# Gate rows through DRAM: 64-byte rows and a reordering copy on GpSimd in place of a four-byte scatter

## Chip, cores and metric

One Trainium2 chip, eight cores. Each core computes one of the eight batch elements, with its own copy of all weights, and no data passes between cores. The metric is the device time of the slowest core, in microseconds.

## What is computed

One layer of a diffusion backbone. For the change it matters how the gates enter:

```
mod_lat = silu(c) @ w_ada + b_ada                    # (B, 6 * 2048)
sh_m, sc_m, g_m, sh_f, sc_f, g_f = split(mod_lat, 6)
hx  = rmsnorm(x, norm_mix) * (1 + sc_m) + sh_m
mix = concat(pool_mixer(hx @ w_in), attention(hx @ w_in, ctx)) @ w_out
x   = x + g_m * mix                                  # g_m: one number per channel
hf  = rmsnorm(x, norm_ffn) * (1 + sc_f) + sh_f
x   = x + g_f * ((silu(hf @ w_gate) * (hf @ w_up)) @ w_down)
out = rmsnorm(x, final_norm)
```

There are 2048 tokens and 2048 channels per batch element, 8 query heads of 128 and an FFN width of 5632.

## The kernel before

The kernel runs three stages: the modulated input projection with the norms and rotations of q and k; attention with the pooling mixer filled in between; then, twice for 1024 tokens each, the output projection, the FFN and the final norm. An object of class `Sched` records each instruction by hand on one of five engine queues. It works out waits from the keys that an operation reads and writes, and every queue runs strictly in program order: a wait holds up all that stands behind it on its engine. Nearly all tensors are byte ranges of one SBUF tensor, `arena`, so the profile shows most operands as "arena".

Attention is 32 units (four blocks of 512 queries by eight heads) of nine steps. `attention_step` emits the score matmuls (L689) and the Exp on ScalarE (L692), a piece of the pooling mixer in some steps (L664 to L676), the value matmuls (L703), and at the end of a unit a reciprocal (L709) and a scaling (L710) on VectorE, with a transpose later (L718, L720).

In this stage four of the six modulation vectors are computed too, on VectorE instead of TensorE. `wt_load` brings blocks of 1 MB of transposed `w_ada` over the SP queue into three buffers; `wt_sum` multiplies a block by silu(c), held in all partitions, and sums along the row (L632). Five blocks are done in every two units, 64 in all. Block 16q+b leaves channels 128b to 128b+127 of vector q in column 16q+b of `modf`, one channel per partition. After 16 blocks L638 adds the bias. For q = 0 and q = 3, the gates g_m and g_f, the channels must lie along the free dimension in every partition, because L819 multiplies them into tiles of tokens. So L642 writes the 128x16 columns to the DRAM tensor `grow` in channel order, and L643 reads the 2048 numbers back to all 128 partitions of `GB[:, 0]` or `GB[:, 1]`. Both are issued by GpSimd; they are the only work that it has in attention. `GB[:, 2]` holds the final norm's weights, loaded over SP at the start of attention (L781).

Behind the second gate in GpSimd's order stand the weight loads of the last stage (`ring3_load`, first `wo`), and behind the last weight block in SP's order the eight loads of x (`x1_load`); both need buffers that attention frees step by step. All DMAs are recorded by `Sched.dma`, so their line is L111; the profile tells them apart by tensor names.

Of the kernel before, what the change touches and what calls it, by code (L numbers as in the profile page):

```python
# [9 lines left out]
F32 = mybir.dt.float32  # L10
# [6 lines left out]
D = 2048  # L17
# [166 lines left out]
def build_program():  # L184
    nc = bass.Bass("TRN2", target_bir_lowering=False)

    def din(name, shape):
        return nc.dram_tensor(name, list(shape), F32, kind="ExternalInput").ap()
# [9 lines left out]
    fn_d = din("fn", [D])  # L198
# [6 lines left out]
    rope_d = din("rope", [128, 2, 16, 64])  # L205
    pfix_d = din("pfix", [128, 4, 2, 8])
    crow_d = din("crow", [D])
    grow_d = nc.dram_tensor("grow", [2, D], F32, kind="Internal").ap()
    out_d = nc.dram_tensor("out", [T, D], F32, kind="ExternalOutput").ap()

    s = Sched()
    with contextlib.ExitStack() as st:
# [4 lines left out]
        def buf(off, shape, dt):  # L217
            return Buf(arena, ARENA_W, off, shape, dt)

        def bank(b):  # L220
            return P[b // 2][:, (b % 2) * 512:(b % 2) * 512 + 512]

        def bank_bf(b, n):
            return bank(b).bitcast(BF16)[:, 0:n * 128].rearrange("p (a b) -> p a b", a=n)

        def ps(b):
            return ("ps", b)
# [5 lines left out]
        GB = buf(O_GB, [128, 3, D], F32)  # L233
# [206 lines left out]
        for c in range(4):  # L440
            for piece in wada_mods(4 + c, ascale[c], 7):
                piece()
            for a in range(2):
                s.op("dve", lambda e, a=a, c=c: e.scalar_tensor_tensor(out=ABv[:, a, 4 * c:4 * c + 4], in0=modsb[:, 16 + 4 * c:20 + 4 * c, a], scalar=1.0, in1=vecs[:, 4 * c:4 * c + 4],
                                                                       op0=ALU.add, op1=ALU.mult),
                     reads=[("mod", 4 + c), "vecs"], writes=[("AB%d" % a, c)])
# [179 lines left out]
        def wt_load(blk):  # L626
            if blk < 64:
                s.dma("sp", wt[blk % 3].ap, wadat_d[blk], "g_wt%d" % (blk % 3), writes=[wt[blk % 3].k()])

        def wt_sum(blk):  # L630
            w_ = wt[blk % 3]
            s.op("dve", lambda e: e.scalar_tensor_tensor(out=w_.ap, in0=w_.ap, scalar=1.0, in1=crow.ap, op0=ALU.mult, op1=ALU.mult, accum_out=modf[:, blk:blk + 1]),  # L632
                 reads=[w_.k(), crow.k()], writes=[w_.k(), ("mf", blk)])
            wt_load(blk + 3)
            if blk % 16 == 15:
                q = blk // 16
                mv = modf[:, 16 * q:16 * q + 16]
                s.op("dve", lambda e: e.tensor_tensor(out=mv, in0=mv, in1=bcol[:, 32 + 16 * q:48 + 16 * q], op=ALU.add),  # L638
                     reads=[("mf", i) for i in range(16 * q, 16 * q + 16)] + ["bcol"], writes=[("mfp", q)])
                if q in (0, 3):  # L640
                    gi = q // 3
                    s.dma("pool", grow_d[gi].rearrange("(b p) -> p b", p=128), mv, "g_gr", reads=[("mfp", q)], writes=[("grow", gi)], slow=True)  # L642
                    s.dma("pool", GB.ap[:, gi, :], grow_d[gi].partition_broadcast(128), "g_gb", reads=[("grow", gi)], writes=[GB.k(gi)])  # L643

        def pool_pieces(idx):
            g, i = idx // 4, idx % 4
# [67 lines left out]
        def emit_ot(u):  # L714
            i, h = units[u]
            ob = osb[u % 2]
            pT = bank_bf(7, 4)
            s.op("pe", [lambda e, qb=qb: e.transpose(out=pT[:, qb, :], in_=ob.ap[:, qb * 128:(qb + 1) * 128], identity=ident) for qb in range(4)],  # L718
                 reads=[ob.k(), "ident"], writes=[ps(7)])
            s.op("dve", lambda e: e.tensor_copy(out=QT.ap[:, h, i * 512:(i + 1) * 512], in_=bank(7).bitcast(BF16)[:, 0:512]), reads=[ps(7)], writes=[QT.k(h, (i * 512, (i + 1) * 512))])  # L720
# [9 lines left out]
        def attention_step():  # L730
            si = at_si["i"]
            at_si["i"] += 1
            if si + 1 < len(steps):
                emit_qk(si + 1)
            if si in fill:
                fill[si]()
            if si >= 1:
                emit_pv(si - 1)
            if si >= 9 and si < len(steps) and steps[si][1] == 4:
                emit_ot(steps[si][0] - 1)  # L740
            if 0 <= si < len(steps) and steps[si][1] in ((2, 4, 7) if steps[si][0] % 2 else (2, 4)) and wn["i"] < 64:
                wt_sum(wn["i"])
                wn["i"] += 1
# [34 lines left out]
            if n >= NI:  # L778
                attention_step()

        s.dma("sp", GB.ap[:, 2, :], fn_d.partition_broadcast(128), "g_sm0", writes=[GB.k(2)])  # L781
        while at_si["i"] <= len(steps):
            attention_step()
        emit_ot(31)
        s.op("dve", lambda e: e.scalar_tensor_tensor(out=ABv[:, 2, :], in0=modf[:, 32:48], scalar=1.0, in1=vecs[:, 16:32], op0=ALU.add, op1=ALU.mult),
             reads=[("mfp", 2), "vecs"], writes=["AB2"])

# [107 lines left out]
        for p in range(2):  # L895
# [17 lines left out]
            for q in range(4):  # L913
# [18 lines left out]
                for n in range(4):  # L932
                    slot = ring3_take()
                    w3 = slot.ap.rearrange("p (k c) -> p k c", k=11)
                    for t in range(8):
                        s.op("pe", [lambda e, fl=fl, t=t, w3=w3: e.matmul(bank(t), lhsT=actT.ap[:, fl, t * 128:(t + 1) * 128], rhs=w3[:, fl, :], start=(fl == 0), stop=(fl == 10))  # L936
                                    for fl in range(11)],
                             reads=[slot.k(), actT.k(None, (t * 128, (t + 1) * 128))], writes=[ps(t)])
                        evac_residual(t, t, n, 1, q == 3)
                    ring3_load()  # L940
            for t in range(8):
                rs = rstd_of(t)
                s.op("dve", lambda e, t=t, rs=rs: e.scalar_tensor_tensor(out=x1.ap[:, t, :], in0=x1.ap[:, t, :], scalar=rs, in1=GB.ap[:, 2, :], op0=ALU.mult, op1=ALU.mult),  # L943
                     reads=[x1.k(t), ("rs3", t), GB.k(2)], writes=[x1.k(t)])
# [98 lines left out]
```

How the kernel before makes its waits and increments, by code:

```python
                def body(e):  # L126
                    for item in self.prog[engname]:
                        if item[0] == "wait":
                            e.wait_ge(sems[item[1]], item[2])
                        else:
                            _, fns, semk, inc = item
                            ins = None
                            for f in fns:
                                ins = f(e)
                            ins.then_inc(sems[semk], inc)
```

## Time and profile before

| | us |
|---|---|
| runs, median of 3 | 2949.62 |
| runs, lowest and highest | 2948.25, 3105.07 |
| the profiled execution | 2945.67 |
| its span on the slowest core (core 7) | 2944.1 |
| TensorE busy on that core | 2745.3 (93%) |
| VectorE / ScalarE / GpSimd busy | 1060.2 / 724.0 / 149.9 |

The span runs from the first to the last instruction of the profiled core. The profile is of one execution, and its times within the span are microseconds from its start. Attention lies between about 420 and 780 us.

### The profile page before, as it was taken

The page shows a single profiled execution, that of the slowest core. Times are in us where ns is not written, and L with a number is a line of the kernel's source. Part 1 is how long each engine was busy: PE and PEld are TensorE (multiplying, and loading weights), DVE is VectorE, ACT ScalarE, POOL GpSimd, SP SyncE. Part 2 cuts the span into 40 slices and gives each one's busy share as a digit, 9 for nine tenths or more (in the row PEclk, how much of TensorE's full clock was granted, in tenths as well). Part 3 has the DMA queues.
Part 4 walks back from the last instruction along what each step waited for, and adds up shares of the span by engine and source line. Part 5 has one row for each costly group of instructions (what it writes and reads, how often), then busy time and mean ns, then how long its engine had stood idle before and what let it go on. Part 6 is the DMA issues. An engine that isn't in the chain of part 4 may idle for free.

```text
span 2944.1 us, 39881 instructions; the slowest of 8 cores (2930.6 to 2944.1 us)
## 1 busy us (share of the span) xinstructions
PE 2745.3 (93%) x15444; PEld 1351.3 (46%) x15444; DVE 1060.2 (36%) x1689; ACT 724.0 (25%) x1235; POOL 149.9 (5%) x275
## 2 busy tenths in 40 slices
PE   3799988898998999999999999699999999999995
PEld 2444446665544444444444444244444444444442
DVE  2337666775332133124124116341142142133136
ACT  3313677787524000000000012142000000000012
POOL 1002320000000000000000000000000000000000
PEclk7799999999999999999999999799999999999998
DMA  9881137877433444443444444843444443443443
GB/s 220 212 159 29 30 104 216 272 259 182 119 71 58 78 82 75 74 88 63 77 81 76 75 83 88 252 72 54 76 79 72 75 90 67 77 80 71 74 86 134
DMA packets 40170, 311.29 MB, mean 106 GB/s; under 512 B 5168, under 2 KB 5424, under 8 KB 5680
## 3 DMA queue, kind: packets, MB, share of 16 engines
q0 software_dynamic: 25008, 205.71, 37.2%
q1 hardware_dynamic: 14976, 103.02, 11.0%
q8 instruction: 126, 2.06, 0.3%
q14 instruction: 60, 0.49, 0.1%
HBM read 475.58 MB, written 16.79 MB: 167 GB/s over the span
## 4 chain that ended last, share of the span: by engine, by line
PE 86%; DMA 6%; DVE 3%; issue 2%; ACT 2%; POOL 0%; DVEq 0%; another core or an unknown queue 0%; SPq 0%; ACTq 0%; POOLq 0%
PE ps L883 41%; PE ps L936 21%; PE ps L407 9%; PE ps L839 5%; PE ps L703 4%; PE ps L689 4%; DMA out<-arena 2%; DMA arena<-wada 1%; DMA arena<-x 1%; DMA arena<-wadat 1%; ACT arena L361 1%; DVE arena L632 1%; DVE arena L943 1%; DVE arena L710 1%; DMA arena<-wo 1%
## 5 line engine op out<-in xcount | busy, mean ns | idle before, releaser
L883 PE MATMUL ps<-arena 128*128 128x512 bf16 x5632 | 1224.1, 380 | 12.3 <-ACT arena L871 4.4
L883 PEld LDWEIGHTS ps<-arena 128*128 128x128 bf16 x5632 | 552.2, 98 | 682.1 <-issue 22.9
L936 PE MATMUL ps<-arena 128*128 128x512 bf16 x2816 | 609.1, 379 | 0.0
L888 DVE TENSOR_TENSOR arena<-ps,arena 128x512 bf16<-128x512 f32 x176 | 121.8, 692 | 1093.1 <-PE ps L883 1084.7
L887 ACT ACTIVATE arena<-ps 128x512 f32<-128x512 f32 x176 | 105.0, 597 | 1546.6 <-PE ps L883 1546.6
L936 PEld LDWEIGHTS ps<-arena 128*128 128x128 bf16 x2816 | 275.7, 98 | 332.1
L819 DVE TENSOR_TENSOR arena<-ps,arena 128x512 f32<-128x512 f32 x320 | 221.2, 691 | 322.9 <-PE ps L936 233.2
L407 PE MATMUL ps<-arena 128*128 128x512 bf16 x1312 | 302.7, 389 | 5.8 <-DVE arena L393 5.8
L692 ACT ACTIVATE arena<-ps 128x1024 bf16<-128x1024 f32 x288 | 276.9, 1022 | 75.5 <-PE ps L689 67.0
L839 PE MATMUL ps<-arena 128*128 128x512 bf16 x1024 | 233.0, 391 | 31.3 <-DVE arena L819 27.0
L820 DVE TENSOR_TENSOR arena<-arena 128x512 f32<-128x512 f32 x320 | 221.7, 693 | 71.5 <-DMA arena<-x 38.6
L703 PE MATMUL ps<-arena 128*128 128x129 bf16 x2304 | 181.4, 222 | 29.4 <-DVE arena L710 18.3
L703 PEld LDWEIGHTS ps<-arena 128*128 128x128 bf16 x2304 | 154.7, 99 | 98.0 <-issue 43.4
L407 PEld LDWEIGHTS ps<-arena 128*128 128x128 bf16 x1312 | 128.4, 100 | 155.0 <-issue 21.8
L689 PE MATMUL ps<-arena 128*128 128x512 bf16 x576 | 176.7, 389 | 5.3 <-ACT arena L692 5.2
L839 PEld LDWEIGHTS ps<-arena 128*128 128x128 bf16 x1024 | 101.5, 100 | 162.2 <-issue 48.7
L822 ACT ACTIVATE arena<-arena 128x512 f32<-128x512 f32 x128 | 80.8, 631 | 296.4 <-DVE arena L820 291.0
L632 DVE SCALAR_TENSOR_TENSOR arena<-arena 128x2048 f32<-128x2048 f32 x64 | 146.0, 2283 | 15.7 <-DMA arena<-wadat 15.6
L111 POOL DMA_DIRECT2D arena<-wgu x88 | 46.5, 529 | 1281.5 <-PE ps L883 984.3
L376 PE MATMUL ps<-arena 128*128 128x128 bf16 x288 | 27.6, 281 | 61.9 <-DVE arena L364 40.0
L376 PEld LDWEIGHTS ps<-arena 128*128 128x128 bf16 x288 | 26.0, 131 | 64.8 <-issue 64.1
L578 ACT ACTIVATE arena<-ps,arena 128x128 f32<-128x128 f32 x164 | 47.9, 369 | 17.4 <-DVE arena L577 16.1
(84 smaller groups left out, 954.0 us busy)
## 6 DMA issues: line engine op xcount, KB each, us to landing
arena<-wgu POOLq DMA_DIRECT2D x88, 1024.0 KB, 8.4
arena<-wadat SPq DMA_DIRECT2D x64, 1024.0 KB, 6.3
arena<-wd POOLq DMA_DIRECT2D x32, 1408.0 KB, 9.8
arena<-x POOLq DMA_DIRECT2D x16, 1024.0 KB, 17.8
arena<-wada POOLq DMA_DIRECT2D x8, 2048.0 KB, 31.0
arena<-x SPq DMA_DIRECT2D x16, 1024.0 KB, 9.6
arena<-wo POOLq DMA_DIRECT2D x16, 1024.0 KB, 9.0
out<-arena SPq DMA_DIRECT2D x16, 1024.0 KB, 6.9
```

The lines of the kernel that those rows point to most:

```text
L407: s.op("pe", [lambda e, kc=kc: e.matmul(bank(b), lhsT=src.ap[:, kc, t * 128:(t + 1) * 128], rhs=slot.ap[:, kc, :], start=(kc == 0), stop=( ...
L632: s.op("dve", lambda e: e.scalar_tensor_tensor(out=w_.ap, in0=w_.ap, scalar=1.0, in1=crow.ap, op0=ALU.mult, op1=ALU.mult, accum_out=modf[: ...
L689: s.op("pe", [lambda e, c=c: e.matmul(P[pp][:, c * 512:(c + 1) * 512], lhsT=kT.ap[:, h // 4, (2 * pr + c) * 128:(2 * pr + c + 1) * 128], r ...
L692: s.op("act", lambda e: e.activation(out=E[si % 4].ap, in_=P[pp][:], func=AF.Exp), reads=[ps(2 * pp), ps(2 * pp + 1)], writes=[E[si % 4].k()])
L703: fns.append(lambda e, c=c, ch=ch, qb=qb: e.matmul(bank(4 + qb // 2)[:, (qb % 2) * 129:(qb % 2) * 129 + 129], lhsT=Eb.ap[:, c * 512 + qb * ...
L819: s.op("dve", lambda e: e.tensor_tensor(out=tb.ap, in0=bank(b), in1=GB.ap[:, gidx, cr[0]:cr[1]], op=ALU.mult), reads=[ps(b), GB.k(gidx, cr ...
L820: s.op("dve", lambda e: e.tensor_tensor(out=xs, in0=tb.ap, in1=xs, op=ALU.add), reads=[tb.k(), x1.k(t, cr)], writes=[x1.k(t, cr)])
L839: s.op("pe", [lambda e, kc=kc, t=t, tr=tr: e.matmul(bank(t), lhsT=cat_ap(kh * 8 + kc, *tr), rhs=w3[:, kc, :], start=(kh == 0 and kc == 0), ...
L883: s.op("pe", [lambda e, kc=kc, g_=g_, b=b: e.matmul(bank(b), lhsT=w4[:, g_, kc, :], rhs=cat_ap(kc, *cr), start=(kc == 0), stop=(kc == 15)) ...
L887: s.op("act", lambda e: e.activation(out=sgb.ap, in_=bank(gb_), func=AF.Silu), reads=[ps(gb_)], writes=[sgb.k()])
L888: s.op("dve", lambda e: e.tensor_tensor(out=actT.ap[:, fl, ar[0]:ar[1]], in0=bank(ub_), in1=sgb.ap, op=ALU.mult), reads=[ps(ub_), sgb.k()] ...
L936: s.op("pe", [lambda e, fl=fl, t=t, w3=w3: e.matmul(bank(t), lhsT=actT.ap[:, fl, t * 128:(t + 1) * 128], rhs=w3[:, fl, :], start=(fl == 0) ...
```

## The change

Three edits. `grow` becomes a tensor of 2 x 128 x 16, and the gate columns are written to it as they lie, one row of 16 numbers (64 bytes) per partition. The read back to all partitions goes to `GB[:, 2]` and keeps that order (channel 128b+p at place 16p+b); a new GpSimd copy puts the numbers into channel order in `GB[:, 0]` or `GB[:, 1]`, reading with a step of 16 elements and writing in sequence. Since `GB[:, 2]` is now in use during attention, the load of the final norm's weights moves on SP from the start of attention to behind it in program order, just ahead of the x loads; it waits for the second copy.

```diff
@@ -205,7 +205,7 @@
-    grow_d = nc.dram_tensor("grow", [2, D], F32, kind="Internal").ap()
+    grow_d = nc.dram_tensor("grow", [2, 128, 16], F32, kind="Internal").ap()
@@ -639,8 +639,10 @@
                 if q in (0, 3):
                     gi = q // 3
-                    s.dma("pool", grow_d[gi].rearrange("(b p) -> p b", p=128), mv, "g_gr", reads=[("mfp", q)], writes=[("grow", gi)], slow=True)
-                    s.dma("pool", GB.ap[:, gi, :], grow_d[gi].partition_broadcast(128), "g_gb", reads=[("grow", gi)], writes=[GB.k(gi)])
+                    s.dma("pool", grow_d[gi], mv, "g_gr", reads=[("mfp", q)], writes=[("grow", gi)])
+                    s.dma("pool", GB.ap[:, 2, :], grow_d[gi].rearrange("p b -> (p b)").partition_broadcast(128), "g_gb", reads=[("grow", gi)], writes=[GB.k(2)])
+                    s.op("pool", lambda e: e.tensor_copy(out=GB.ap[:, gi, :].rearrange("q (b p) -> q b p", b=16), in_=GB.ap[:, 2, :].rearrange("q (p b) -> q b p", b=16)),
+                         reads=[GB.k(2)], writes=[GB.k(gi)])
@@ -778,10 +780,10 @@
-        s.dma("sp", GB.ap[:, 2, :], fn_d.partition_broadcast(128), "g_sm0", writes=[GB.k(2)])
         while at_si["i"] <= len(steps):
             attention_step()
         emit_ot(31)
+        s.dma("sp", GB.ap[:, 2, :], fn_d.partition_broadcast(128), "g_sm0", writes=[GB.k(2)])
```

## Rows read from the trace of the kernel before

**Rows 1.** The page's head, its busy time of engines, and core 1's span.

```profile
span 2944.1 us, 39881 instructions; the slowest of 8 cores (2930.6 to 2944.1 us)
PE 2745.3 (93%) x15444; PEld 1351.3 (46%) x15444; DVE 1060.2 (36%) x1689; ACT 724.0 (25%) x1235; POOL 149.9 (5%) x275
...
core 1: 2931.7 us, clock 0.966
```

**Rows 2.** Busy time in stretches of 10 us, with granted clock, DMA share, GB/s.

```profile
core 7: us, PE busy (x) PEld busy (x) DVE busy (x) ACT busy (x) POOL busy (x), PEclk, DMA share, GB/s
480.00:490.00 10.00, 9.60 (x107) 6.93 (x107) 8.94 (x11) 8.86 (x10) 0.00 (x0) 1.00 0.60 214
500.00:510.00 10.00, 6.67 (x74) 4.80 (x74) 3.41 (x5) 4.51 (x5) 0.00 (x0) 1.00 0.26 10
...
720.00:730.00 10.00, 0.00 (x0) 0.00 (x0) 0.00 (x0) 0.93 (x2) 0.15 (x1) 0.76 1.00 79
730.00:740.00 10.00, 9.60 (x79) 6.73 (x80) 1.59 (x4) 5.91 (x7) 1.46 (x3) 0.72 1.01 277
```

**Rows 3.** GpSimd in time: start, duration, instruction, [idle before it, releaser].

```profile
729.85 0.55 POOL L111 DMA_DIRECT2D arena<-grow  x1 [23.67 <-DMA grow<-arena]
```

**Rows 4.** VectorE: waits from 494 to 545, L632 in all, one in time.

```profile
DVE arena L632 <- DMA arena<-wadat: 15.6, 3, 10.1
...
L632 DVE SCALAR_TENSOR_TENSOR arena<-arena 128x2048 f32<-128x2048 f32 x64 | 146.0, 2283 | 15.7 <-DMA arena<-wadat 15.6
...
531.73 2.29 DVE L632 SCALAR_TENSOR_TENSOR arena<-arena 128x2048 f32<-128x2048 f32 x1 [1.96 <-DMA arena<-wadat]
```

**Rows 5.** TensorE in time, at the end of the second hole.

```profile
730.40 0.72 PE L703 MATMUL ps<-arena 128*128 128x129 bf16 x5 [10.45 <-issue]
```

**Rows 6.** DMA issues of the whole run: count, size each, median us to landing.

```profile
arena<-fn SPq DMA_DIRECT2D x1, 1024.0 KB, 9.8
...
arena<-cmat POOLq DMA_DIRECT2D x1, 32.0 KB, 4.1
...
grow<-arena POOLq DMA_DIRECT2D x2, 8.0 KB, 24.3
```

**Rows 7.** VectorE in time on core 7: the reciprocal that ends a unit.

```profile
499.13 0.18 DVE L709 RECIPROCAL arena<-ps 128x4 f32<-128x4 f32 x1 [1.62 <-PE ps L703]
...
534.84 0.18 DVE L709 RECIPROCAL arena<-ps 128x4 f32<-128x4 f32 x1
...
555.06 0.18 DVE L709 RECIPROCAL arena<-ps 128x4 f32<-128x4 f32 x1 [1.95 <-PE ps L703]
...
716.73 0.18 DVE L709 RECIPROCAL arena<-ps 128x4 f32<-128x4 f32 x1 [2.76 <-PE ps L703]
...
749.48 0.18 DVE L709 RECIPROCAL arena<-ps 128x4 f32<-128x4 f32 x1 [2.50 <-PE ps L703]
...
769.18 0.18 DVE L709 RECIPROCAL arena<-ps 128x4 f32<-128x4 f32 x1 [2.23 <-PE ps L703]
```

**Rows 8.** The same view on core 1.

```profile
716.58 0.18 DVE L709 RECIPROCAL arena<-ps 128x4 f32<-128x4 f32 x1 [2.50 <-PE ps L703]
...
739.38 0.18 DVE L709 RECIPROCAL arena<-ps 128x4 f32<-128x4 f32 x1 [2.50 <-PE ps L703]
```

**Rows 9.** GpSimd's groups of instructions: busy us, mean ns, idle before.

```profile
L542 POOL TENSOR_TENSOR arena<-arena 128x128 f32<-128x128 f32 x48 | 20.7, 432 | 59.4 <-DVE arena L596 59.3
```

**Rows 10.** GpSimd and VectorE in time, before attention, on core 7.

```profile
249.26 0.43 DVE L603 TENSOR_TENSOR arena<-arena 128x256 bf16<-128x256 f32 x1
...
264.07 0.43 POOL L544 TENSOR_TENSOR arena<-arena 128x128 f32<-128x128 f32 x1 [1.52 <-DVE arena L599]
264.11 0.67 DVE L603 TENSOR_TENSOR arena<-arena 128x256 bf16<-128x256 f32 x1
```

**Rows 11.** SP, TensorE and VectorE in time, from attention to the next stage.

```profile
704.25 76.79 SPq L111 DMA_DIRECT2D arena<-x  x8
...
779.85 20.45 PE L839 MATMUL ps<-arena 128*128 128x512 bf16 x94
...
796.53 0.69 DVE L820 TENSOR_TENSOR arena<-arena 128x512 f32<-128x512 f32 x1 [0.17 <-DVE arena L819]
```

## The prediction

> **What bounds the kernel now.** I read the cores first: their spans run from 2930.6 to 2944.1 us, and the slowest, core 7, is the one profiled; core 1 ends 12.4 us before it [rows 1]. The page gives TensorE (PE) 93% of the span [rows 1], so a change off the PE can only pay where the PE stands still. The next view is therefore the table by stretches around the two gate transfers. In ordinary attention the PE is busy 9.60 of 10 us; after the first transfer it is busy 6.67, and between 720 and 730, after the second, 0.00. The clock granted to it falls as well once it has stood, to 0.72 [rows 2].
>
> The third view is GpSimd's (POOL) order of time. Each gate is written to DRAM and read back, and the read back waits for the write: 23.67 us before 729.85, the second of two such rows; the first is alike, after 494 [rows 3]. Both holes lie inside these waits. In the first, VectorE (DVE) waits three times for the weight blocks of L632, 15.6 us in all, which is every wait of that kind in the run [rows 4], while the DMA engines moved 10 GB/s where they had moved 214 [rows 2]. In the second the PE stands for 10.45 us with a releaser called "issue" (nothing that the profile shows), and goes on at 730.40, about when the write has landed [rows 5]. The write carries 8 KB, takes 24.3 us to land [rows 6], and is made of 2048 four-byte elements. I take their number to be the cause of both holes; no row isolates this.
>
> What the holes cost is read from the pace of attention. Each of its 32 units ends with one L709, so two units across a hole stand against two undisturbed ones. First hole: 534.84 - 499.13 = 35.71 against 555.06 - 534.84 = 20.22, so 15.5 us. Second: 749.48 - 716.73 = 32.75 against 769.18 - 749.48 = 19.70, so 13.0 us. Sum 28.5 [rows 7]. On core 1 the second hole takes only 739.38 - 716.58 = 22.80 [rows 8], so 3.1 us. If its first is as long as core 7's, its span without holes is 2931.7 - 18.6 = 2913.1, and core 7's 2944.1 - 28.5 = 2915.6: cores 12.4 us apart come within 3 us. So the holes cost the span about one to one, and largely set which core is slowest.
>
> **The change part by part.** *The write* becomes 128 rows of 64 bytes. The nearest row is the smaller cmat load, 128 rows by the same queue, which landed in 4.1 us; the other bound is that nothing improves, 24.3 us [rows 6]. In proportion to elements it would be 24.3 / 2048 x 128 = 1.5 us. I take **4**. It then holds little up, so both holes go: **-15.5 and -13.0**, bounds from nothing to all of 28.5.
>
> *The read back* has the same bytes as before (1 MB to all partitions), now into slot 2 of GB. At gate 0 it still runs beside the weight blocks. Its bounds are the final-norm load, a transfer of the same shape inside the same stream, which landed in 9.8 us [rows 6] and is followed by no wait of L632, so 0; and the 1.96 us that L632 waits behind the read back now [rows 4]. **+1**.
>
> *The copy* on GpSimd (128x2048 f32, read with a step of 64 bytes) has no row. Bounds are VectorE's own pass over 128x2048 f32, 2.28 us [rows 4], and GpSimd's products of 128x128 at a mean of 432 ns [rows 9], times 16 = 6.9 us. I take **6**, near the GpSimd row. Does VectorE stand meanwhile? The L544 product ran from 264.07 to 264.50; the L603 that started at 264.11 took 0.67 us instead of the 0.43 of the L603 at 249.26, as if it had begun when L544 ended [rows 10]. L603 reads two operands from SBUF, and so does L632, which comes five times in two units, about every 4 us. At gate 0 the next L632 should wait for the copy, less up to 4 - 2.3 = 1.7 us of other VectorE work in between: 5 us of VectorE. Since 15.6 us of VectorE waits went with 15.5 us of attention, most of that reaches the PE: **+4** (0 to 7). At gate 1 no L632 is left, and VectorE's other work in attention has at most one operand in SBUF: **0**.
>
> The Trainium skill, SBUF — State Buffer, section "Who interferes with whom", states this as a lock: a VectorE instruction with two SBUF inputs and a GpSimd instruction that reads SBUF exclude each other, and the second to start is blocked fully. The L603 pair agrees (0.67 against 0.43 us) [rows 10]. The skill's GPSIMD Engine Reference, section "Performance pitfalls for Q7 kernels", charges about 2.9 cycles per element for reads whose step exceeds 8 bytes; at that page's 1.2 GHz this is an estimate of 2048 x 2.9 / 1.2 = 4.9 us, by which my +4 would be +3.
>
> *New waits.* The copy waits on GpSimd for the read back, and behind it at gate 1 stand the first two loads of wo. On SP the final-norm load moves past the weight blocks to just ahead of the next stage's eight x loads and waits for the second copy; those eight stand behind it. They start at 704.25 now, when the last weight block is done [rows 11]. That moment becomes 704.3 - 15.5 + 5 = 693.8. Issue (0.5), write (4), issue (0.5), read back (10, after final-norm's 9.8), copy (6): wo and x are released at about 715. Attention, which ends at 780 now, would end at 780 - 28.5 + 5 = 756, and the first x is needed at 796.5 - 23.5 = 773 [rows 11]. At 214 GB/s [rows 2] the two wo loads, sharing evenly with SP's, are in after 4 MB or 20 us: 735, 21 us early. All seven loads that find their buffers free (final-norm, two wo, four x) take 34 us: 749, 24 us early. Both delays lie under attention and cost **0**; beyond some 20 us more they would show. Taking the final-norm load out of the early stream gains nothing, since no wait stood behind it there.
>
> *Sum.* -15.5 - 13.0 + 1 + 4 = -23.5 on core 7. Core 1 starts from 2913.1 and pays the same 5, so the slowest core ends near 2921. The profiled execution took 2945.67 for its span of 2944.1; it becomes 2922.2. The median of the runs, 2949.62, lies 4 us above it, and I carry that over: **2926 us**.
>
> **Rivals.**
> 1. *Only the first hole closes.* The PE's "issue" wait has another cause, for instance the x loads that SP starts at 704.25 [rows 11]. For it: no releaser is named. Against it: from 730 to 740 x, wo and the read back filled the DMA engines (share 1.01) and the PE ran 9.60 of 10 [rows 2]. Time: 2926 + 13 = 2939.
> 2. *The copy costs nothing*, being short or lying in VectorE's gaps. For it: VectorE has about a tenth of idle time (8.94 of 10 busy [rows 2]). Against it: the stretched L603. Time: 2949.6 - 28.5 + 1 = 2922.
> 3. *The change doesn't do what it says*: the write takes its 24 us whatever its elements are. For it: nothing else of 8 KB is written in the trace. Against it: cmat's 4.1 us. Time: 2949.6 + 4 = 2954.
> 4. *Slower: a slow strided copy that holds L632 out.* At gate 0 it costs its own length, so the 28.5 us are spent when it lasts some 28 us, 14 ns per element against 3.4 by rows 9's mean; from 27 us on, wo is late at gate 1 too. At 40 us: gate 0 gives 40 - 15.5 = +24.5; gate 1 has wo 34 us later against 21 of slack, +13 - 13 = 0. Time: 2949.6 + 24.5 + 1 = 2975. Against it: six times the price of GpSimd's products.
>
> **How the numbers follow.** Forecast 0.63, rival 1 0.14, rival 2 0.13, rival 3 0.06, rival 4 0.04. The forecast's own range is 2918 to 2933: a copy cost of 0 to 7, a read back of 0 to 2, and the 4 us by which runs and profile differ. With rivals 1 and 2 the range is 2917 to 2940, which leaves out about 0.12. Two per cent, about what a measurement of this kernel can tell from no change, is 59 us; both holes together are 28.5, and the copy of rival 4 would have to last over 55 us. So within 2%: 0.96, faster 0.01, slower 0.03.
>
> **What the profile after would show.** The write lands within 5 us, twice. L709 keeps 10 to 10.3 us per unit, but for one or two units at gate 0 that are some 5 us longer in sum, with one L632 held or stretched beside the copy. No PE "issue" wait of 10 us stands late in attention, and the clock stays at 1.00 there. The copy lasts 5 to 7 us, the wo loads are issued some 20 us after the last weight block, and the eight spans lie closer together. I am wrong if the copy exceeds 15 us, if the PE still stands for 10 us late in attention, or if the first matmul of L839 waits for wo.

## The result, and the profile after

The changed kernel takes 2921.78 us in the median (2920.70 to 2923.30); its ratio to the kernel before is 0.9908, with a 95% interval from 0.9884 to 0.9932. Measured again, it is 0.9922 (0.9895 to 0.9949). So it is faster by 0.8 to 0.9%: little, but clear of no change. The profiled execution goes from 2945.67 to 2920.70 us. In some executions below, some cores ran a stretch at a lower granted clock than the others; attention is then compared on the cores that are named.

First the cores of the changed kernel (span, mean granted clock):

```profile
core 1: 2917.1 us, clock 0.970
...
core 3: 2919.2 us, clock 0.969
...
core 7: 2916.2 us, clock 0.971
```

Core 7 falls from 2944.1 to 2916.2, by 27.9 us; core 1 only from 2931.7 to 2917.1, by 14.6 [rows 1]. The spread over eight cores shrinks from 13.5 to 9.1 us, and another core, 3, is now the slowest and the one profiled. Next the stretches around the two gates on core 3 ([rows 2] show core 7; busy us of PE, PEld, DVE, ACT, POOL; granted clock; DMA share; GB/s):

```profile
500.00:510.00 10.00, 9.50 (x103) 6.87 (x101) 9.18 (x11) 8.20 (x10) 4.37 (x1) 0.92 0.96 324
510.00:520.00 10.00, 9.66 (x108) 6.86 (x107) 8.59 (x11) 8.64 (x10) 0.00 (x0) 0.99 0.88 282
690.00:700.00 10.00, 9.90 (x122) 7.47 (x120) 2.68 (x5) 8.62 (x11) 2.38 (x3) 1.00 0.27 108
720.00:730.00 10.00, 9.66 (x100) 6.53 (x100) 2.72 (x5) 8.86 (x10) 0.00 (x0) 1.00 0.98 281
```

Where the PE had 6.67 and 0.00 busy us of 10 [rows 2], it now has 9.50 to 9.90, and the DMA engines move 324 GB/s in the slot in which they had moved 10. Both holes are closed. GpSimd's order of time on that core (start, duration, [idle before, releaser]) shows the new transfers and copies:

```profile
490.79 0.60 POOL L111 DMA_DIRECT2D grow<-arena  x1 [86.32 <-DVE arena L638]
496.71 0.53 POOL L111 DMA_DIRECT2D arena<-grow  x1 [5.31 <-PE ps L676]
505.25 4.37 POOL L644 COPY arena<-arena 128x2048 f32<-128x2048 f32 x1 [8.01 <-DMA arena<-grow]
689.84 0.55 POOL L111 DMA_DIRECT2D grow<-arena  x1 [180.22 <-DVE arena L638]
692.13 0.53 POOL L111 DMA_DIRECT2D arena<-grow  x1 [1.75 <-ACT arena L694]
698.54 3.69 POOL L644 COPY arena<-arena 128x2048 f32<-128x2048 f32 x1 [5.87 <-DMA arena<-grow]
702.16 1.06 POOL L111 DMA_DIRECT2D arena<-wo  x2
```

GpSimd waits 5.3 and 1.75 us for the write where it had waited 23.7 [rows 3]; the copy takes 3.69 us undisturbed. On core 7, whose two holes were the longest in sum, the ends of units on VectorE now read:

```profile
499.23 0.18 DVE L711 RECIPROCAL arena<-ps 128x4 f32<-128x4 f32 x1 [1.62 <-PE ps L705]
...
519.39 0.18 DVE L711 RECIPROCAL arena<-ps 128x4 f32<-128x4 f32 x1 [0.34 <-PE ps L705]
...
539.61 0.18 DVE L711 RECIPROCAL arena<-ps 128x4 f32<-128x4 f32 x1 [1.95 <-PE ps L705]
...
681.26 0.18 DVE L711 RECIPROCAL arena<-ps 128x4 f32<-128x4 f32 x1 [1.62 <-PE ps L705]
...
701.01 0.18 DVE L711 RECIPROCAL arena<-ps 128x4 f32<-128x4 f32 x1 [2.50 <-PE ps L705]
...
720.76 0.18 DVE L711 RECIPROCAL arena<-ps 128x4 f32<-128x4 f32 x1 [2.50 <-PE ps L705]
```

The two units of gate 0 take 20.16 us where they took 35.71, against 20.22 for the two that follow, now and before [rows 7]. At gate 1 two units take 19.75 us, and the next two 19.75. From the first to the last of these reciprocals core 7's attention lasts 311.15 us instead of 339.98: 28.8 us less, all 28.5 of the holes and no charge for the copy or the read back. Core 3's attention is 4.2 us longer than core 7's; 0.9 of that stands at gate 0 and the rest in units away from both gates.

### The profile page after: what moved, and what is told of

Its sections match the earlier page's. It is cut to its first block, busy times and chain, and to the rows that moved or that the text cites. A ratio compares the mean times of both kernels' runs of the same rounds, so it can differ in the third digit from the quotient of the medians.

```text
span 2919.2 us, 39886 instructions; the slowest of 8 cores (2910.1 to 2919.2 us)
## 1 busy us (share of the span) xinstructions
PE 2740.0 (94%) x15444; PEld 1348.1 (46%) x15444; DVE 1061.0 (36%) x1689; ACT 724.4 (25%) x1235; POOL 156.4 (5%) x277
## 3 DMA queue, kind: packets, MB, share of 16 engines
q1 hardware_dynamic: 14976, 103.02, 10.5%
## 4 chain that ended last, share of the span: by engine, by line
PE 88%; DMA 5%; DVE 3%; ACT 2%; issue 1%; POOL 0%; DVEq 0%; another core or an unknown queue 0%; SPq 0%; ACTq 0%; POOLq 0%
PE ps L885 41%; PE ps L938 21%; PE ps L407 9%; PE ps L841 6%; PE ps L705 4%; PE ps L691 4%; DMA out<-arena 2%; DMA arena<-wada 1%; DMA arena<-x 1%; ACT arena L361 1%; DVE arena L632 1%; DVE arena L945 1%; DVE arena L712 1%; DMA arena<-wgu 1%; DMA arena<-wo 1%
## 5 line engine op out<-in xcount | busy, mean ns | idle before, releaser
L705 PE MATMUL ps<-arena 128*128 128x129 bf16 x2304 | 180.7, 222 | 12.9 <-DVE arena L712 12.2
L632 DVE SCALAR_TENSOR_TENSOR arena<-arena 128x2048 f32<-128x2048 f32 x64 | 147.6, 2308 | 0.0
L376 PEld LDWEIGHTS ps<-arena 128*128 128x128 bf16 x288 | 23.5, 122 | 65.7 <-issue 64.8
```

The source lines that it names most:

```text
L705: fns.append(lambda e, c=c, ch=ch, qb=qb: e.matmul(bank(4 + qb // 2)[:, (qb % 2) * 129:(qb % 2) * 129 + 129], lhsT=Eb.ap[:, c * 512 + qb * ...
```

## The experiments

Theory T: the 2048 elements of the write are the cause of both holes. Rival R: the second hole came from the x loads, which the change also moved. Then two theories about the copy: P, that VectorE's wait for it reaches the PE, as the prediction charged; and S, that VectorE's slack takes it. The yardstick is the length of attention between its first and last reciprocal: 332.3 to 343.0 us over the eight cores before, 311.1 to 315.3 after. A ratio is that of a kernel's time to the time of the kernel before, run beside it.

**x loads back ahead of the copy.**

```diff
-        s.dma("sp", GB.ap[:, 2, :], fn_d.partition_broadcast(128), "g_sm0", writes=[GB.k(2)])
...
         for t in range(8):
             x1_load(0, t)
+        s.dma("sp", GB.ap[:, 2, :], fn_d.partition_broadcast(128), "g_sm0", writes=[GB.k(2)])
```

> The changed kernel with one thing undone: the eight x loads stand again directly behind the last weight block on SP, and the final-norm load stands behind them, so the x loads no longer wait for the second copy. Theory T (both holes come from the number of elements of the write, wherever the x loads are): 2922 us as the changed kernel, within 3; no wait of 5 us or more of the PE in the last 60 us of attention; x loads issued at about 690 instead of 702. Rival R (the second hole came from the x loads being under way while the gate was written, and closed because the change put them behind the copy): the PE stands again for some 10 us and two units take 32 instead of 19.7 us: 2922 + 13 = 2935 us.

Measured: ratio 0.9924 (0.9877 to 0.9972). SP, GpSimd and VectorE in time on core 2:

```profile
685.65 65.45 SPq L111 DMA_DIRECT2D arena<-x  x8
...
686.39 0.55 POOL L111 DMA_DIRECT2D grow<-arena  x1 [176.46 <-DVE arena L638]
695.25 0.54 POOL L111 DMA_DIRECT2D arena<-grow  x1 [8.31 <-ACT arena L694]
...
687.88 0.18 DVE L711 RECIPROCAL arena<-ps 128x4 f32<-128x4 f32 x1 [1.35 <-PE ps L705]
...
707.62 0.18 DVE L711 RECIPROCAL arena<-ps 128x4 f32<-128x4 f32 x1 [2.44 <-PE ps L705]
```

The x loads start before the second gate's write, as they did before the change. The write is slowed by them (8.3 us of waiting against 1.75), but the two units take 19.74 us: no hole. Attention lasts 311.1 or 311.2 us on cores 2 to 7. R falls. Moving the x loads neither closed the hole nor gained anything else.

**Only the write put back.**

```diff
-    grow_d = nc.dram_tensor("grow", [2, 128, 16], F32, kind="Internal").ap()
+    grow_d = nc.dram_tensor("grow", [2, D], F32, kind="Internal").ap()
...
-                    s.dma("pool", grow_d[gi], mv, "g_gr", reads=[("mfp", q)], writes=[("grow", gi)])
+                    s.dma("pool", grow_d[gi].rearrange("(b p) -> p b", p=128), mv, "g_gr", reads=[("mfp", q)], writes=[("grow", gi)], slow=True)
...
+                    s.op("pool", lambda e: e.tensor_copy(out=GB.ap[:, gi, :], in_=GB.ap[:, 2, :]),
```

> The changed kernel with only the write put back: 2048 four-byte elements into channel order, read back to slot 2 and copied without reordering; final-norm and x loads still wait for the second copy. T: the write lands in about 24 us again, both holes are back, and the time is that of the kernel before, 2948 to 2952 us. R: the write is as slow, but with the x loads behind the copy the second hole stays closed: 2922 + 15.5 = 2937 us. If the write's element count is not the cause of anything (rival 3 turned round): 2922 us.

Measured: ratio 0.9998 (0.9959 to 1.0036), as before the change. VectorE and GpSimd in time on core 2:

```profile
495.35 0.18 DVE L711 RECIPROCAL arena<-ps 128x4 f32<-128x4 f32 x1 [1.62 <-PE ps L705]
...
533.15 0.18 DVE L711 RECIPROCAL arena<-ps 128x4 f32<-128x4 f32 x1
...
704.78 0.18 DVE L711 RECIPROCAL arena<-ps 128x4 f32<-128x4 f32 x1 [1.35 <-PE ps L705]
...
735.03 0.18 DVE L711 RECIPROCAL arena<-ps 128x4 f32<-128x4 f32 x1 [2.44 <-PE ps L705]
...
722.68 0.55 POOL L111 DMA_DIRECT2D arena<-grow  x1 [18.19 <-DMA grow<-arena]
729.06 1.90 POOL L644 COPY arena<-arena 128x2048 f32<-128x2048 f32 x1 [5.83 <-DMA arena<-grow]
```

Both holes return, 37.80 - 20.2 = 17.6 us and 30.25 - 19.75 = 10.5 us on this core, the second with no x load in flight. On cores 0 to 5 attention lasts 333.6 to 339.6 us. The write alone makes the holes: T holds. The copy without reordering takes 1.90 us instead of 3.69.

**The same write from SP's queue.**

```diff
-                    s.dma("pool", grow_d[gi].rearrange("(b p) -> p b", p=128), mv, "g_gr", reads=[("mfp", q)], writes=[("grow", gi)], slow=True)
+                    s.dma("sp", grow_d[gi].rearrange("(b p) -> p b", p=128), mv, "g_gr", reads=[("mfp", q)], writes=[("grow", gi)], slow=True)
```

> The kernel before with its four-byte write issued by SP instead of GpSimd, all else as it was; behind it on SP stand weight blocks and x loads. T (the elements hold the DMA engines, whoever issues them): the write takes about 20 us or more again and both holes stay, 2945 to 2960 us. If the holes come from GpSimd's way of making descriptors: the write lands in a few us and the time falls to about 2922.

Measured, in the kernel before: ratio 1.002 (0.9998 to 1.0043). DMA issues (count, KB, median us to landing) and VectorE's wait around gate 0:

```profile
grow<-arena SPq DMA_DIRECT2D x2, 8.0 KB, 19.1
...
DVE arena L632 <- DMA arena<-wadat: 15.6, 4, 8.9
```

It lands in 19.1 us instead of 24.3, and VectorE again waits 15.6 us for weight blocks; attention lasts 335.3 to 338.9 us. The holes don't hang on who issues the write.

**Fewer, larger elements.** Two kernels between: 512 elements of 16 bytes, below, and 1024 of 8 in the same way, with 8 for 4 pieces. The copy then goes by quarters or eighths.

```diff
-    grow_d = nc.dram_tensor("grow", [2, 128, 16], F32, kind="Internal").ap()
+    grow_d = nc.dram_tensor("grow", [2, 4, 128, 4], F32, kind="Internal").ap()
...
-                    s.dma("pool", grow_d[gi], mv, "g_gr", reads=[("mfp", q)], writes=[("grow", gi)])
+                    s.dma("pool", grow_d[gi].rearrange("a p b -> p a b"), mv.rearrange("p (a b) -> p a b", a=4), "g_gr", reads=[("mfp", q)], writes=[("grow", gi)], slow=True)
```

> The changed kernel with the write cut into 512 elements of 16 bytes (four per partition), read back the same way and reordered by four copies of a quarter each. T with a price per element (24.3 us for 2048, so 12 ns each): the write lands in about 6 to 8 us; the holes, which at 2048 elements cost 15.5 and 13, shrink to about nothing, since the buffers of weight blocks and the PE's own lead cover some us: 2922 to 2926 us. If a write pays by its bytes or by being a write to DRAM, this kernel can't differ from the changed one by more than its four smaller copies: 2922 us.

> The same with 1024 elements of 8 bytes (eight per partition) and eight copies of an eighth. T: the write lands in some 12 to 14 us, half of the 24.3; holes of less than half the old ones, since a fixed cover of some us is taken off each: 2926 to 2936 us. If the holes only come with elements below 8 bytes: 2922 us.

Measured: ratios 0.9918 (0.9891 to 0.9945) and 0.9933 (0.9910 to 0.9956). DMA issues around gate 0 and then gate 1, first for 512 elements (core 0), then for 1024 (core 6):

```profile
grow<-arena POOLq DMA_DIRECT2D x1, 8.0 KB, 7.3
...
grow<-arena POOLq DMA_DIRECT2D x1, 8.0 KB, 2.8
```

```profile
grow<-arena POOLq DMA_DIRECT2D x1, 8.0 KB, 10.5
...
grow<-arena POOLq DMA_DIRECT2D x1, 8.0 KB, 7.5
```

| elements | landing at gate 0 / gate 1, us | L632's waits for weight blocks at gate 0, us | hole at gate 0 / gate 1, us |
|---|---|---|---|
| 128 (the change) | 5.2 to 7.0 / 1.7 | 0 to 1.4 | 0 to 0.9 / 0 |
| 512 | 6.9 to 10.2 / 2.5 to 4.3 | 1.7 to 4.0 | 0.4 to 4.1 / 0 |
| 1024 | 8.2 to 12.9 / 4.0 to 7.5 | 3.5 to 7.1 | 3.6 to 6.8 / 0 to 0.5 |
| 2048 (before) | 24.2 / 24.3 (core 7) | 7.8 to 17.3 | 14 to 16 / 3 to 13 |

(Over the cores; holes against attention of 311.1 us without any. At gate 0 they contain what L632 was held by the copies, 1.7 us at most for 128 and 1.4 for 512 elements, and what a lower clock costs after the PE has stood. On one core of a second profile of the change, below, the copy alone cost 6.2 us.) The 1024 elements landed sooner than the 12 to 14 us expected. Landings, waits and holes grow with the number of elements at equal bytes, but not in proportion. Cover of some us is taken off, as expected; and at gate 1, where no weight block is due, 1024 elements cost at most 0.5 us and 2048 up to 13 us. Fewer elements are larger elements here: no run tells their number from their size.

**Sixteen short writes.**

```diff
-                    s.dma("pool", grow_d[gi].rearrange("(b p) -> p b", p=128), mv, "g_gr", reads=[("mfp", q)], writes=[("grow", gi)], slow=True)
+                    for b_ in range(16):
+                        s.dma("pool", grow_d[gi, b_ * 128:(b_ + 1) * 128].unsqueeze(1), mv[:, b_:b_ + 1], "g_gr%d" % b_, reads=[("mfp", q)], writes=[("grow", gi, b_)], slow=True)
```

> The kernel before with its 2048 four-byte elements sent as 16 writes of one column each (128 elements, each write with its own semaphore) instead of one write; the read back waits for all 16. It tells two ways apart in which the elements could hold the others up. Theory B (a long run of elements of one transfer is what the weight blocks and the program loads wait behind; between short transfers the DMA engines take others in turn): the holes shrink to a few us in sum, the time goes to 2925 to 2932 us. Theory E (the engines' time for 2048 elements is the cost, however they are grouped): both holes stay, 2945 to 2952 us; with each of the 16 paying a fixed part as well, GpSimd is busy for some 9 us and the last write lands 25 us or more after the first is issued.

Measured, in the kernel before: ratio 1.0057 (1.0034 to 1.0080), slower. GpSimd's order of time and VectorE's wait around gate 0 on core 0:

```profile
490.60 8.57 POOL L111 DMA_DIRECT2D grow<-arena  x16 [85.82 <-DVE arena L638]
534.11 0.54 POOL L111 DMA_DIRECT2D arena<-grow  x1 [34.93 <-issue]
...
DVE arena L632 <- DMA arena<-wadat: 28.4, 6, 12.9
```

The same elements in short transfers hold everything up longer: VectorE waits 28.4 us for weight blocks on this core (20.7 to 28.4 over the cores, against 7.8 to 17.3 before), and attention lasts 346.2 to 359.8 us. Theory B, a long run of one transfer that others must wait behind, falls. E's holes stay, and are longer than it said; that each transfer adds a part of its own is argued, not shown.

**The price of the copy.** Without it (the read back goes straight to the gate's slot, first diff; this kernel leaves the reordering out, and its final-norm load stands at the start of attention as before the change), and with it two times (second diff) and four times:

```diff
-                    s.dma("pool", GB.ap[:, 2, :], grow_d[gi].rearrange("p b -> (p b)").partition_broadcast(128), "g_gb", reads=[("grow", gi)], writes=[GB.k(2)])
-                    s.op("pool", lambda e: e.tensor_copy(out=GB.ap[:, gi, :].rearrange("q (b p) -> q b p", b=16), in_=GB.ap[:, 2, :].rearrange("q (p b) -> q b p", b=16)),
-                         reads=[GB.k(2)], writes=[GB.k(gi)])
+                    s.dma("pool", GB.ap[:, gi, :], grow_d[gi].rearrange("p b -> (p b)").partition_broadcast(128), "g_gb", reads=[("grow", gi)], writes=[GB.k(gi)])
```

```diff
                     s.op("pool", lambda e: e.tensor_copy(out=GB.ap[:, gi, :].rearrange("q (b p) -> q b p", b=16), in_=GB.ap[:, 2, :].rearrange("q (p b) -> q b p", b=16)),
                          reads=[GB.k(2)], writes=[GB.k(gi)])
+                    s.op("pool", lambda e: e.tensor_copy(out=GB.ap[:, gi, :].rearrange("q (b p) -> q b p", b=16), in_=GB.ap[:, 2, :].rearrange("q (p b) -> q b p", b=16)),
+                         reads=[GB.k(2)], writes=[GB.k(gi)])
```

> The changed kernel without the copy: the 64-byte rows are read back straight into the slots of the gates, so the gates multiply the wrong channels (the reordering is left out), and the final-norm load is back at the start of attention. Theory P (the step of the prediction: a VectorE wait at gate 0 reaches the PE): 4 us less than the changed kernel, 2918 us. Theory S (VectorE has enough slack in attention to take a wait of a few us): the same as the changed kernel, 2922 us within 2.

> The changed kernel with the copy made four times in a row at each gate, some 15 us of GpSimd instead of 3.7. P: VectorE's L632 is held for most of it at gate 0, some 10 to 13 us less the gaps between copies, and the PE loses that: 2930 to 2934 us. S: L632 gets in between the copies and VectorE makes up for the rest: 2922 to 2926 us. At gate 1 wo and x are issued 11 us later, which both theories take as hidden (20 us of slack); if it isn't, the first matmul of the output projection waits for wo.

> The changed kernel with the copy made twice at each gate. One copy holds L632 for 1.7 us and costs the attention nothing; four hold it for 7.4 us in four pieces and cost 7.0 us of attention. Two should hold it for about 1.7 + 3.2 = 4.9 us. Theory S2 (VectorE has a fixed slack of 2 us or so and passes on the rest): attention 2.5 to 4 us longer than with one copy, 2924 to 2926 us. Theory S3 (VectorE makes up for any hold that is over within a unit, and only longer rows of them count): no more than 1 us, 2922 to 2923 us.

Measured: without the copy 0.9893 (0.9832 to 0.9954), twice 0.9946 (0.9926 to 0.9966), four times 0.9932 (0.9890 to 0.9975). The intervals overlap; the length of attention is sharper: 311.1 to 311.2 us without the copy on all cores; with one 311.1 (core 7 above), and in a second profile of the changed kernel 311.1 to 311.2 on seven cores and 317.3 on core 7; 314.8 to 315.3 with two (317.3 on core 6); 318.0 to 318.2 with four (cores 0 to 3, 6 and 7). GpSimd and VectorE in time with four copies on core 2:

```profile
505.67 5.26 POOL L644 COPY arena<-arena 128x2048 f32<-128x2048 f32 x1 [6.31 <-DMA arena<-grow]
511.05 5.59 POOL L646 COPY arena<-arena 128x2048 f32<-128x2048 f32 x1
...
509.10 3.98 DVE L632 SCALAR_TENSOR_TENSOR arena<-arena 128x2048 f32<-128x2048 f32 x1
513.35 5.44 DVE L632 SCALAR_TENSOR_TENSOR arena<-arena 128x2048 f32<-128x2048 f32 x1
521.18 3.26 DVE L632 SCALAR_TENSOR_TENSOR arena<-arena 128x2048 f32<-128x2048 f32 x1
526.33 3.81 DVE L632 SCALAR_TENSOR_TENSOR arena<-arena 128x2048 f32<-128x2048 f32 x1
```

L632 takes 2.28 us alone. Beside the four copies it is held 1.70, 3.16, 0.98 and 1.53 us, 7.4 in sum, and attention pays 7.0. Beside two it is held 1.7 + 3.2 = 4.9 and attention pays 4. Beside one, in the two profiles of the changed kernel, it is held 1.7 at most on all cores but one, and attention pays nothing on most of them. On core 7 of the second profile one copy is enough (GpSimd, VectorE and TensorE in time, then the stretches from 505 to 515 us):

```profile
501.99 3.66 POOL L644 COPY arena<-arena 128x2048 f32<-128x2048 f32 x1 [6.69 <-DMA arena<-grow]
...
502.09 5.71 DVE L632 SCALAR_TENSOR_TENSOR arena<-arena 128x2048 f32<-128x2048 f32 x1
507.73 0.17 DVE L711 RECIPROCAL arena<-ps 128x4 f32<-128x4 f32 x1
...
508.84 1.03 PE L705 MATMUL ps<-arena 128*128 128x129 bf16 x8 [4.05 <-DVE arena L712]
...
505.00:510.00 5.00, 1.16 (x9) 1.00 (x10) 4.79 (x7) 0.30 (x1) 0.65 (x1) 0.79 0.45 149
510.00:515.00 5.00, 5.00 (x34) 3.54 (x33) 1.80 (x2) 2.79 (x3) 0.00 (x0) 0.53 0.92 308
```

Here the copy began just ahead of the L632 that stands directly before the reciprocal, and held it 3.4 us. The reciprocal came 3.4 us late, the PE waited 4.05 us for the scaling behind it (L712), and then ran at a granted clock of 0.53 for 5 us, near the lower of its two levels (1.2 GHz). This unit is 3.4 us longer and the next 2.7: one copy cost 6.2 us. With two copies on core 2 the unit of the second hold is 2.4 us longer, and the next, which begins at a clock of 0.66, 1.6.

So neither theory's size holds for four copies: 7.0 us, where P said 8 to 12 and S at most 4. What a hold cost hung on which L632 it met, and on the lower clock granted after the PE had stood. S2's fixed slack is not shown: 1.7, 0.9 and 0.4 us went free beside one, two and four copies, none on core 7 of the second profile, though S2's 2.5 to 4 us for two copies is about what was measured. At gate 1 the four copies delay wo and x by 11 us, and no unit there is longer.

**The changed kernel again.**

> The changed kernel unaltered, in five rounds against the kernel before, to see how small a difference these runs can tell: the prediction held that it takes some 2 per cent. If that is right, the interval of the ratio reaches over 1.000 or is wider than 1 per cent; if not, the ratio is again 0.990 to 0.992 with an interval of a few tenths of a per cent.

Measured: 0.9922 (0.9895 to 0.9949). The half-width is 0.27%, so 0.8% is told from nothing, and the 2% of the prediction was far too wide a bound. The core with 317.3 us of attention was not the slowest of its execution (2910.8 against 2916.6 us).

## Why the prediction was right or wrong

**The cause: right, and now shown.** The prediction called the element count the cause and said that no row isolated it. Put back alone, the write brings both holes back; from another queue it still makes them. What was varied is 8 KB in more and smaller pieces; number and size of the pieces went together.

**The size of the holes: right.** 28.5 us were read from the units of core 7, and its attention became 28.8 us shorter. Subtracting core 1's 18.6 us foretold 2913.1; it came to 2917.1, 4 us off; core 7 was foretold 2915.6 without any charge and came to 2916.2. As said, the cores came closer together.

**The write: 4 us taken, 5.2 to 7.0 and 1.7 measured.** At gate 0 it landed later than the "within 5 us" that the profile was to show, and it stayed off the path at both gates.

**The terms that failed: +1 and +4.** Core 7 was to fall by 23.5 us and fell by 27.9: the 4.4 us between are these two terms. (They are not all of the gap between 2926 and 2921.8. Core 3 is now the slowest, so the profiled execution came only 1.5 us under its forecast of 2922.2; the rest is the 4 us carried over to the median, which lies 1.1 above the profiled execution.) The read back's +1 is 0: without the copy, attention is 311.2 us long at most, with no unit stretched at the gate. The copy's +4 is 0 on most cores of the profiled execution and at most 0.9; in the second profile it is 0 on seven cores and 6.2 on one, with the two stretched units that the prediction described, so the bounds of 0 to 7 hold. Two sizes in its working were off. The copy takes 3.69 us, not 6: it takes 231 ns per 128 elements, where GpSimd's product of two tensors, by which it was scaled, takes 432. And VectorE is held on most cores not for 5 us but for 1.7. In time on core 3, the changed kernel:

```profile
503.83 2.28 DVE L632 SCALAR_TENSOR_TENSOR arena<-arena 128x2048 f32<-128x2048 f32 x1
...
507.81 3.96 DVE L632 SCALAR_TENSOR_TENSOR arena<-arena 128x2048 f32<-128x2048 f32 x1
```

The copy of 505.25 waited for the L632 that runs to 506.11, worked through the 1.7 us in which VectorE had other things to do, and ended at 509.62. The L632 issued at 507.81 ended at 511.77, 2.28 us before which is 509.49, when the copy was about done. So it was held by 1.7 us, and attention paid at most 0.9 for that. The equation "15.6 us of waiting, 15.5 us of attention" is no rule for short holds: this hold of 1.7 us was nearly free, and one of 3.4 us before the reciprocal cost 6.2.

This is the lock of the Trainium skill (SBUF — State Buffer, "Who interferes with whom"), to within 0.2 us: the second to start waits for the end of the first, in both directions. The price that the Trainium skill gives for the strided read (GPSIMD Engine Reference, "Performance pitfalls for Q7 kernels"), an estimate of 4.9 us in the prediction, is above the 3.69 us measured, and lies nearer to it than the 6 us that I took.

**The step that failed: 2% as the limit of what can be told.** "Two per cent, about what a measurement of this kernel can tell from no change" rested on no row. It put a saving that the sum itself gave as 0.8% together with no change, at a chance of 0.96. The measured ratio has a half-width of 0.24%, and 0.9908 is clear of 1; the half-widths of all runs here lie between 0.2 and 0.6%. The time lies in the range; to lump 0.8% together with no change was wrong. The times shown beforehand hinted at it, with 1.4 us (0.05%) between the two faster of three runs, though two runs are little to go by.

**The rivals.** 1 (only the first hole closes) was answered by the x loads put first: they slow the write to 8.3 us and leave the PE running. 2 (the copy costs nothing, 2922) is what happened on most cores, at a chance of 0.13; that the time came out at its 2922 is partly luck, since the profiled execution fell by only 25.0 us, with core 3 the slowest now, and the median fell by 27.8. The row that I held against it, the stretched L603, shows that a hold exists and not how long one lasts or which instruction it meets. 3 is refuted by the landing of 1.7 us. 4 would have needed a copy of 28 us; it took 3.69 undisturbed and 5.7 at most.

**The moved load.** wo and x were issued 13 us after the last weight block on core 3, not some 20, and the first matmul of the output projection didn't wait for them. Right, with more room than said.

**What stays open.** Why the PE stood for 10 us at the second gate with no releaser named. With only the write put back, no x load and no weight block was under way there, and the engines stood all the same. On core 2 of that kernel, 710 to 720 us and then ScalarE in time:

```profile
710.00:720.00 10.00, 3.96 (x48) 2.89 (x46) 0.70 (x2) 2.05 (x2) 0.00 (x0) 0.87 0.00 0
...
720.87 1.02 ACT L694 ACTIVATE arena<-ps 128x1024 bf16<-128x1024 f32 x1 [8.00 <-remote]
```

The profile shows no byte moved by the DMA engines in these 10 us. ScalarE stood for 8.00 us, with a releaser that is only called "remote", and the PE waited for ScalarE. The write itself was under way until 722, so the DMA share does not count the time of its elements, and how they hold others up is not shown. The program's own loads share the DMA engines. Of the kernel before, from 705 to 730 us, the queue of such loads shows on core 7 (packets, MB, share of 16 engines):

```profile
q8 instruction: 1, 0.02, 1.7%
```

and of the changed kernel from 685 to 760 us on core 3:

```profile
q8 instruction: 7, 0.11, 0.5%
```

That is 0.017 x 16 x 25 = 6.8 us of one engine for a single load before, and 0.005 x 16 x 75 / 7 = 0.9 us after. By the same working the one load took 2.4 and 5.6 us on cores 1 and 3 of the kernel before, where the PE's longest "issue" wait was 1.0 and 1.7 us, and 11.2 and 14.0 us on cores 0 and 2, where it was 9.3 and 10.4. That the PE waited for its program is argued from this, not shown. Why 2048 elements cost the PE up to 13 us there, and 1024 at most 0.5, is open for the same reason.

## What to carry to other kernels

Look at a small transfer's element count before its bytes: 8 KB in 2048 pieces cost this kernel 28 us on core 7 at two places where it was itself "hidden": at the first, other transfers stood still, and with them the engines behind; at the second the engines stood for a reason that the profile doesn't name. It can pay to write rows as they lie and reorder on an idle engine afterwards. What a hold of another engine costs depends on the instruction that it meets: the same copy cost nothing where slack followed and 6.2 us just before the reciprocal. And whether a change can be told from none should be read from the spread of the kernel's own times.

## What the runs showed of the hardware

- A write of 8 KB to DRAM landed in 1.7 us as 128 elements, in 2.5 to 4.3 as 512, 4.0 to 7.5 as 1024 and 24.3 as 2048 (gate 1; the last on core 7, beside x loads). Of sixteen writes of 128 four-byte elements the last was done 34.9 us after all had been issued (core 0, gate 0), and they held others up longer than one write of 2048 (20.7 to 28.4 against 7.8 to 17.3 us of VectorE's waits).
- While a write of 2048 elements ran, the other queues nearly stopped at gate 0: 10 GB/s where 214 had flowed [rows 2], and 10 GB/s from 500 to 505 us on core 7 when SP had issued it (it landed in 24.3 and 19.1 us).
- GpSimd's copy of 128x2048 f32 took 3.69 us reading with a step of 64 bytes and 1.90 us reading in sequence.
- The hold between GpSimd's copy and VectorE's two-operand pass goes both ways: the copy stretched from 3.69 to as much as 5.7 us, L632 from 2.28 to as much as 5.71.
